# A decoder step in split fp32: the feed-forward's down operands loaded on ScalarE's queue, their low parts spread over two slots, and token sums ahead of the norm's root

## The chip, the cores and the metric

The kernel runs on one core of one Trainium2 chip, as one launch. Its time is the device time in microseconds: a median of 3466.89 over three runs (3462.76 to 3468.05). One further execution was profiled, and all rows here are from it. TensorE is written PE, VectorE DVE, ScalarE ACT, GpSimd POOL, SyncE SP, as the profile names them.

## The reference

One inference step of a two-layer decoder with width 1024 for a prompt of 1024 tokens and 8 x 8 sample tokens, everything in fp32. Layer 0 mixes tokens by dilated window attention and a state-space scan, layer 1 by window attention with sinks. The change lies in the feed-forward that follows in both layers:

```
for i in range(DEPTH):                      # DEPTH = 2
    h = rmsnorm(x, g_pre_mix[i])
    mix, ... = mixer_ab(h, ...) if i % 2 == 0 else mixer_c(h, ...)
    x = x + rmsnorm(mix, g_post_mix[i])
    hf = rmsnorm(x, g_pre_ffn[i])
    f = square(relu(hf @ w_ff1[i])) @ w_ff2[i]        # 1024 -> 4096 -> 1024
    x = x + rmsnorm(f, g_post_ffn[i])
    gate = sigmoid(rmsnorm(x, g_ple[i]) @ w_ple_gate[i])
    x = x + (p[i] @ w_ple[i]) * gate
```

The step also returns the caches, cut to their last rows; most of their bytes are copied from input to output in DRAM.

## The kernel before

**Products.** Tokens lie along the columns (1088 after padding, two halves of 544), features along the 128 partitions. Every fp32 operand is split into a high part (rounded) and a low part (the rest), and one fp32 product is three matmuls (high x high, low x high, high x low). The feed-forward's two matrix products are cut 2 x 2 and done with seven block products instead of eight, in the order M1, M2, M6, M5, M7, M3, M4 (line 82). Weights come in slots of 1 MB: 16 *up* slots per layer (the first two plain with four products, 14 fast with seven) and 16 *down* slots, two to a *down block*. So a down block is 14 products of 24 matmuls, and the two slots s = 0 and s = 1 of a block share their seven right-hand operands.

**Who does what.** SP issues all transfers in the order of its program: weight slots (`feed_ff`, L414), the mixtures of the hidden activations into a DRAM tensor `hid` (`store_hid`, L676 to L680), their way back (`load_hid`, L686), a part of the cache copies (`copy_batch`, L427), and at the start of the down phase the old residual (L727, 4.5 MB, `x_keep`). GpSimd adds and splits the weights of each slot into a ring (`split_products`, L791 to L822). TensorE does the products (`product`, L1385). ScalarE rounds a loaded operand to its high part (`op_highs`, L1916), VectorE makes its low part (`op_lows`, L2666) and adds each product's PSUM half into the sum (`accumulate`, L2719 to L2723). The seven operands of block b + 1 are made while slot s = 1 of block b runs: high j when product j of that slot has freed the old operand, low j behind accumulation j. The loads go through two buffers in turn (`HID_RAW[j % 2]`), and SP issues load j once low part j - 2 is made.

**The start of the feed-forward.** The norm's inverse root isn't waited for by the first matmuls: the token combinations (`raw_t`, L2618, 16 of them, `lows_of_t`, L2625, 16) don't need it, and the results are multiplied by the root when they leave PSUM (L2612, L2631). On ScalarE the logs of three groups of sums and the root (L1510, L1515) stand ahead of four scaled copies (L1895) that the first sums read. The second plain slot's results are taken by `taken` (L2631) and mixed by `mixtures` (L2604 to L2607).

**The seam.** In the last up slot (15) ScalarE rounds operands 0 to 3 of down block 0 between the squares, and VectorE makes their low parts between the additions; operands 4 to 6 follow in block 0. Slot 15's own mixture, which operands of block 7 hold, stands at the slot's end.

Semaphores that the steps name: `op_made` counts low parts, `hid_in` landed loads, `hid_out` landed stores, `tq_raw` token sums, `prod` products, `b12_made` the four copies.

## Time and profile before

| what | value |
| --- | --- |
| median of three runs | 3466.89 us (3462.76 to 3468.05) |
| the profiled execution, its span | 3472.45 us, 3470.7 us |
| PE busy | 3137.5 us, 90% of the span |
| PE weight load, DVE, ACT, POOL busy | 86%, 52%, 30%, 46% |
| mean granted PE clock | 0.951 of full speed |
| up phase, layer 0, 1212.20 to 1475.14 us | PE busy 262.90 of 262.94 us |
| `tmp<-hid` loads | 112 of 544 KB |

A window row gives the busy time of each engine in a stretch, and the difference to the stretch's length is that engine's idle time. In a timeline the bracket behind a row is the idle time of the engine just before it and what ended it. Matmul ends are modelled, so a window's PE time can be too high by a little where matmuls overlap.

### The profile page before, as it was taken

The page shows a single profiled execution, that of the slowest core. Times are in us where ns is not written, and L with a number is a line of the kernel's source. Part 1 is how long each engine was busy: PE and PEld are TensorE (multiplying, and loading weights), DVE is VectorE, ACT ScalarE, POOL GpSimd, SP SyncE. Part 2 cuts the span into 40 slices and gives each one's busy share as a digit, 9 for nine tenths or more (in the row PEclk, how much of TensorE's full clock was granted, in tenths as well). Part 3 has the DMA queues.
Part 4 walks back from the last instruction along what each step waited for, and adds up shares of the span by engine and source line. Part 5 has one row for each costly group of instructions (what it writes and reads, how often), then busy time and mean ns, then how long its engine had stood idle before and what let it go on. Part 6 is the DMA issues. An engine that isn't in the chain of part 4 may idle for free.

```text
span 3470.7 us, 57005 instructions
## 1 busy us (share of the span) xinstructions
PE 3137.5 (90%) x22561; PEld 2992.8 (86%) x22561; DVE 1810.9 (52%) x2207; ACT 1056.0 (30%) x2112; POOL 1590.9 (46%) x946
## 2 busy tenths in 40 slices
PE   5999999995799899989998999897988998799988
PEld 4998998983598799989998899787978997799978
DVE  7625013034644755566766551573375555576654
ACT  3107035062143422221113430692252222111151
POOL 2220220210011599978996222100237998799821
PEclk8999999987799999999999999997999999899999
DMA  2321320348621245557554021002124555644311
GB/s 102 111 85 45 119 88 23 125 149 317 276 93 54 102 171 200 193 177 255 179 182 148 25 101 37 30 0 85 37 99 166 200 197 191 219 138 143 118 37 64
DMA packets 137369, 440.97 MB, mean 127 GB/s; under 512 B 21049, under 2 KB 40697, under 8 KB 114041
## 3 DMA queue, kind: packets, MB, share of 16 engines
q1 hardware_dynamic: 137224, 438.97, 35.6%
q8 instruction: 100, 1.64, 0.2%
q14 instruction: 45, 0.36, 0.0%
HBM read 327.37 MB, written 169.98 MB: 143 GB/s over the span
## 4 chain that ended last, share of the span: by engine, by line
PE 66%; DVE 15%; DMA 7%; ACT 6%; issue 4%; SPq 1%; ACTq 0%; DVEq 0%
PE psum L1385 25%; PE psum L977 21%; PE psum L1002 7%; DMA tmp<-hid 4%; PE psum L915 3%; PE psum L1049 3%; DVE tq L2666 3%; PE psum L1074 2%; PE psum L949 2%; DVE xa L2723 1%; DMA v_sb<-in_v_seen 1%; PE psum L1060 1%; DVE xa L2618 1%; DVE rs L2042 1%; ACT pr L1588 1%
## 5 line engine op out<-in xcount | busy, mean ns | idle before, releaser
L791 POOL CAST w_hi<-w_raw 128x2048 fp32r<-128x2048 f32 x49 | 99.6, 2033 | 1596.1 <-PE psum L977 965.6
L1385 PE MATMUL psum<-tq,w_ring 128*128 128x272 f32 x5088 | 664.4, 291 | 64.5 <-DVE xa L2723 34.5
L1385 PEld LDWEIGHTS psum<-tq,w_ring 128*128 128x128 f32 x5088 | 653.0, 190 | 70.0 <-DVE xa L2723 38.0
L1385 PE MATMUL psum<-h_lo,w_ring 128*128 128x272 f32 x3200 | 491.3, 291 | 16.3 <-DVE xa L2723 12.5
L799 POOL TENSOR_TENSOR w_ring<-w_raw,w_ring 128x1024 fp32r<-128x1024 f32 x240 | 467.5, 1948 | 19.2
L1385 PEld LDWEIGHTS psum<-h_lo,w_ring 128*128 128x128 f32 x3200 | 438.5, 191 | 22.7 <-DVE xa L2723 17.6
L2723 DVE TENSOR_TENSOR xa<-xa,psum 128x1088 f32<-128x1088 f32 x208 | 266.5, 1281 | 170.7 <-PE psum L1385 169.7
L2167 DVE TENSOR_TENSOR sm<-psum,mask 128x512 f32<-128x512 f32 (+1 forms) x160 | 94.4, 590 | 462.8 <-PE psum L1049 458.5
L1385 PE MATMUL psum<-h_hi,w_ring 128*128 128x272 f32 x1792 | 303.5, 292 | 30.2 <-ACT xa L1933 16.1
L977 PE MATMUL psum<-h_hi,w_hi 128*128 128x364 f32 x1392 | 309.3, 331 | 5.5 <-DVE h_lo L2032 5.5
L798 POOL CAST w_ring<-w_raw 128x1024 fp32r<-128x1024 f32 x240 | 262.5, 1094 | 109.3 <-PE psum L1385 78.8
L1385 PEld LDWEIGHTS psum<-h_hi,w_ring 128*128 128x128 f32 x1792 | 257.9, 192 | 31.6 <-ACT xa L1933 16.6
L977 PE MATMUL psum<-h_lo,w_hi 128*128 128x364 f32 x1104 | 245.4, 331 | 5.5 <-DVE h_hi L2072 5.5
L977 PEld LDWEIGHTS psum<-h_hi,w_hi 128*128 128x128 f32 x1392 | 244.3, 190 | 5.9 <-DVE h_lo L2032 5.7
L792 POOL TENSOR_TENSOR w_lo<-w_raw,w_hi 128x2048 fp32r<-128x2048 f32 x49 | 235.8, 4812 | 3.9
L1916 ACT ACTIVATE tq<-tmp 128x1088 fp32r<-128x1088 f32 x64 | 71.4, 1115 | 467.8 <-PE psum L1385 277.0
L1002 PE MATMUL psum<-w_hi,h_hi 128*128 128x256 f32 x648 | 185.5, 286 | 20.9 <-DVE h_lo L2032 19.2
L977 PEld LDWEIGHTS psum<-h_lo,w_hi 128*128 128x128 f32 x1104 | 192.5, 189 | 6.2 <-DVE h_hi L2072 5.8
L977 PE MATMUL psum<-h_hi,w_lo 128*128 128x364 f32 x864 | 191.7, 330 | 0.0
L1002 PE MATMUL psum<-w_hi,h_lo 128*128 128x256 f32 x648 | 184.2, 284 | 0.0
L2666 DVE TENSOR_TENSOR tq<-tmp,tq 128x1088 fp32r<-128x1088 f32 x64 | 129.7, 2028 | 71.9 <-ACT tq L1916 71.8
L1002 PE MATMUL psum<-w_lo,h_hi 128*128 128x256 f32 x576 | 163.7, 284 | 0.0
(365 smaller groups left out, 5902.2 us busy)
## 6 DMA issues: line engine op xcount, KB each, us to landing
w_raw<-in_wall SPq DMA_DIRECT2D x109, 1024.0 KB, 5.0
tmp<-hid SPq DMA_DIRECT2D x112, 544.0 KB, 3.8
kt_sb<-in_kt_seen SPq DMA_DIRECT2D x8, 2304.0 KB, 11.7
hid<-tmp SPq DMA_DIRECT2D x16, 1088.0 KB, 4.2
hid<-rs SPq DMA_DIRECT2D x32, 544.0 KB, 5.1
hid<-xa SPq DMA_DIRECT2D x16, 1088.0 KB, 4.2
va<-in_v_seen SPq DMA_DIRECT2D x8, 1152.0 KB, 12.8
v_sb<-in_v_seen SPq DMA_DIRECT2D x8, 1152.0 KB, 13.9
```

The costliest lines, as they stand in the source:

```text
L791: step(pool.tensor_copy(high[:, 0:n], raw[:, 0:n]))
L792: pool.tensor_tensor(low[:, 0:n], raw[:, 0:n], high[:, 0:n].bitcast(F32), ALU.subtract).then_inc(split, 1)
L798: step(pool.tensor_copy(hi, src))
L799: return pool.tensor_tensor(lo, src, hi.bitcast(F32), ALU.subtract)
L915: mm = pe.matmul(UNIT[m][:, c, :], w[:, kc, m * P:m * P + P], x[:, kc, c * CH:(c + 1) * CH], start=kc == 0 and w is WH and x is XH, stop=k ...
L977: mm = pe.matmul(UNIT[s][:, c, :], w[:, kc, cols], x[:, kc, c * CH:(c + 1) * CH], start=first, stop=last)
L1002: mm = pe.matmul(psum[:, 3 * s + c, 0:256], x[:, kc], w[:, kc, :], start=kc == 0 and x is XH and w is WH, stop=kc == KC - 1 and x is XL)
L1049: mm = pe.matmul(psum[:, k % 2, hh * 256:hh * 256 + nk * P], staged[:, h, :], K[:, kt], start=True, stop=True)
L1385: mm = pe.matmul(psum[:, bank + 2 * m + c, 0:QUARTER], w[:, kc, m * P:m * P + P], x[:, kc, c * QUARTER:(c + 1) * QUARTER], start=fresh and ...
L2167: dve.tensor_tensor(out, psum[:, k % 2, :].rearrange("p (h c) -> p h c", h=2)[:, :, 0:nk * P], m.unsqueeze(1).broadcast_to([P, 2, nk * P]) ...
L2666: dve.tensor_tensor(DOWN_FLAT[j][1], HID_RAW[j % 2], DOWN_FLAT[j][0].bitcast(F32), ALU.subtract).then_inc(op_made, 1)
L2723: ins = dve.tensor_tensor(out, out, src, ALU.subtract if name in ("M5", "M3") else ALU.add)
```

## The change

Four things change.

- The loads of the down operands are issued by ScalarE (`act.dma_start` in a new `load_hid`) and not by SP. From block 1 on there are three buffers: the two halves of `TMP` and `rs2`, the latter for operand 6. The first block uses two free pieces of `XA` as well, its loads 0 and 1 are issued one up slot earlier, and 2 to 5 in the last up slot.
- The low parts are spread: 0 to 4 are made in slot s = 1 behind accumulations 0, 1, 2, 4, 5, and 5 and 6 in the following s = 0 behind accumulations 1 and 3. In the first block low parts 4, 5, 6 stand behind accumulations 0, 1, 3, and the last hidden mixture behind accumulation 2, where it stood at the end of the last up slot.
- Eight of the sixteen token sums are put ahead of the norm's root on VectorE, and the four copies that they read ahead of the last log on ScalarE. The first mixture follows the first low parts, `taken` is split, and GpSimd's first product split waits for the layer's twelfth token sum.
- SP no longer waits for low parts. One cache copy batch moves to before the store of up slot 14, another behind the down loop; the 4.5 MB load is cut in eight, two pieces before the loop and one in each turn.

```diff
+        HID_RAW = [TMP[:, b, 0:PADS].rearrange("p (s n) -> p s n", s=2) for b in range(2)] \
+            + [rs2[:, 0:PADS].rearrange("p (s n) -> p s n", s=2), XA[:, 4:6, first], XA[:, 6:8, first]]
+        def raw_at(j, first_block):
+            return (3, 4, 0, 1, 3, 4, 0)[j] if first_block else (0, 1, 0, 1, 0, 1, 2)[j]
@@ SP, end of the up phase and down phase
                 feed_ff(16, 0)
+                copy_batch(6, 0)
                 store_hid(14, 0)
                 feed_ff(17, 1)
-                sp.wait_ge(hid_out[0], houts[0].at)
-                sp.wait_ge(hid_out[1], houts[1].at)
-                load_hid(0, 0)
-                load_hid(0, 1)
-                for j in range(2, 6):
-                    sp.wait_ge(op_made, ops.at + j - 1)
-                    load_hid(0, j)
                 feed_ff(18, 0)
                 store_hid(15, 1)
...
-                sp.dma_start(XDL, x_keep).then_inc(x_in, 16)
-                copy_batch(6, 0)
+                load_old(6)
+                load_old(7)
+                feed_ff(19, 1)
+                with turns(sp, 6, {wmd: 10, stored: n_copies[1]}) as i:
+                    feed_ff(i * 2 + 20, 0)
+                    load_old(i)
+                    copy_batch(i, 1)
+                    feed_ff(i * 2 + 21, 1)
                 copy_batch(7, 0)
-                with turns(sp, 6, {wmd: 10, ops: 7, stored: n_copies[1]}) as i:
-                    feed_ff(i * 2 + 20, 0)
-                    block_loads(i + 2, i * 2 + 21)
-                    copy_batch(i, 1)
@@ GpSimd, ahead of the first fast slot
+                    pool.wait_ge(tq_raw, 16 * layer + 12)
@@ ScalarE
                 log_of_sums(1)
+                act.wait_ge(sq_made, squ.at)
+                act.wait_ge(x_out, X_OUT[layer])
+                for k in range(4):
+                    act.activation(XA[:, k, second], XA[:, k, second], ACT.Copy, scale=G[:, layer, 2, k:k + 1]).then_inc(b12_made, 1)
                 log_of_sums(2)
...
+                    if last_slot:
+                        act.wait_ge(hid_out[0], hout[0].add(48))
+                        load_hid(0, 2, True)
+                        load_hid(0, 3, True)
+                        for j in (4, 5):
+                            act.wait_ge(op_made, ops.at + j - 3)
+                            load_hid(0, j, True)
+                        op_highs((2, 3))
...
+                def next_highs(b, after=True):
                     for j in range(7):
                         act.wait_ge(prod, prd.at + 7 + j + 1)
-                        op_highs((j,))
+                        op_highs((j,), False)
+                        if j < 4:
+                            act.wait_ge(op_made, ops.at + j + 1)
+                            load_hid(b, j + 2)
+                        elif j == 4 and after:
+                            act.wait_ge(op_made, ops.at + 5)
+                            load_hid(b + 1, 0)
+                    if after:
+                        act.wait_ge(op_made, ops.at + 6)
+                        load_hid(b + 1, 1)
+                        act.wait_ge(op_made, ops.at + 7)
+                        load_hid(b + 1, 6)
@@ VectorE, down phase
-                op_lows((4,))
-                accumulate(0, True, {0: lambda: op_lows((5,)), 1: lambda: op_lows((6,))})
-                every = {j: (lambda j=j: op_lows((j,))) for j in range(7)}
-                accumulate(1, True, every)
+                accumulate(0, True, {**lows_behind({0: 4, 1: 5, 3: 6}, True), 2: last_mixtures})
+                here, next_slot = {1: 5, 3: 6}, {0: 0, 1: 1, 2: 2, 4: 3, 5: 4}
+                accumulate(1, True, lows_behind(next_slot))
...
-                    accumulate(0, False)
-                    accumulate(1, False, every)
+                    accumulate(0, False, lows_behind(here))
+                    accumulate(1, False, lows_behind(next_slot))
```

VectorE at the start of the feed-forward before: the root's consumers L2612 come first, then a mixture (L2604 to L2607), then twelve token sums.

```order
L2612 SCALAR_TENSOR_TENSOR tmp<-psum,sq 128x1092 x2
L2604 TENSOR_TENSOR rs<-tmp 128x544
L2605 TENSOR_TENSOR rs<-tmp,rs 128x544
L2606 TENSOR_TENSOR tmp<-tmp 128x544
L2607 TENSOR_TENSOR sq<-tmp,rs 128x544
L2618 SCALAR_TENSOR_TENSOR xa<-xa,param 128x544 x12
L2625 TENSOR_TENSOR tq<-xa,tq 128x544 x4
```

VectorE at the same place now (`L2641` is the token sum, `L2667` the root's first consumer, `L2648` a low part, `L2654` taking a result from PSUM):

```order
L2641 SCALAR_TENSOR_TENSOR xa<-xa,param 128x544 x8
L2667 SCALAR_TENSOR_TENSOR tmp<-psum,sq 128x1092 x2
L2641 SCALAR_TENSOR_TENSOR xa<-xa,param 128x544 x4
L2648 TENSOR_TENSOR tq<-xa,tq 128x544 x4
L2633 TENSOR_TENSOR rs<-tmp 128x544
L2634 TENSOR_TENSOR rs<-tmp,rs 128x544
L2635 TENSOR_TENSOR tmp<-tmp 128x544
L2636 TENSOR_TENSOR sq<-tmp,rs 128x544
L2641 SCALAR_TENSOR_TENSOR xa<-xa,param 128x544 x4
```

Eight token sums now stand ahead of the root's consumers, and the mixture behind the first low parts.

SP at the start of layer 1's down phase before: `L686` is a load of a hidden operand (five of block 1), `L727` the whole residual, `L427` the cache copies of batches 6 and 7. The loop with the weight slots and the loads of block 2 begins behind them.

```order
L686 DMA tmp<-hid 128x2x544 x5
L727 DMA xd_late<-x_keep 128x8736
L427 DMA out_oks<-in_kt_seen 512x1x120
L427 DMA out_ovs<-in_v_seen 120x512
L427 DMA out_oks<-in_kt_seen 512x1x504
L427 DMA out_ovs<-in_v_seen 120x512
L427 DMA out_ovs<-in_v_seen 384x1x512
L427 DMA out_oks<-in_kt_seen 512x1x120
L427 DMA out_ovs<-in_v_seen 120x512
L427 DMA out_oks<-in_kt_seen 512x1x504
L427 DMA out_ovs<-in_v_seen 120x512
L427 DMA out_ovs<-in_v_seen 384x1x512
```

SP at the same place now: `L691` is the last part of slot 15's store, `L715` is an eighth of the residual, `L425` a weight slot.

```order
L691 DMA hid<-sq 128x544
L715 DMA xd_late<-x_keep 128x1092 x2
L425 DMA w_raw<-in_wall 128x2048
L117 UNCONDITIONAL_BRANCH
L117 ISA
L425 ISA
L425 DMA w_raw<-in_wall 128x2048
L715 ISA
L715 DMA xd_late<-x_keep 128x1092
```

The loads of hidden operands are gone from SP, and no cache copy stands between the up phase and the loop.

ScalarE at the end of a turn of the down loop before: three roundings (`L1916`), of operands 4 to 6, each behind a wait (`L1915`) for its product and its load.

```order
L1916 ACTIVATE h_lo<-tmp 128x1088
L1956 REGISTER_ALU
L1915 REGISTER_ALU
L1916 ACTIVATE h_lo<-tmp 128x1088
L1956 REGISTER_ALU
L1915 REGISTER_ALU
L1916 ACTIVATE h_lo<-tmp 128x1088
```

ScalarE at the same place now, with the last three loads of the turn (`L1909`), each behind a wait:

```order
L1973 REGISTER_ALU
L1916 ACTIVATE h_lo<-tmp 128x1088
L1973 REGISTER_ALU
L1915 ISA
L1916 ACTIVATE h_lo<-sq 128x1088
L1982 REGISTER_ALU
L1909 ISA
L1909 DMA tmp<-hid 128x2x544
L1984 REGISTER_ALU
L1909 ISA
L1909 DMA sq<-hid 128x2x544
```

Each load now stands in the stream of roundings; the last two of a turn, into `tmp` and `sq`, follow the last rounding and are for the block after next.

## Rows read from the trace of the kernel before

**Rows 1.** The page, the chain that ended last: its shares by line.

```profile
PE psum L1385 25%; PE psum L977 21%; PE psum L1002 7%; DMA tmp<-hid 4%; PE psum L915 3%; PE psum L1049 3%; DVE tq L2666 3%; PE psum L1074 2%; PE psum L949 2%; DVE xa L2723 1%; DMA v_sb<-in_v_seen 1%; PE psum L1060 1%; DVE xa L2618 1%; DVE rs L2042 1%; ACT pr L1588 1%
```

**Rows 2.** Windows: length, busy us of PE, PEld, DVE, ACT, POOL; clock; DMA share.

```profile
1163.30:1212.20 48.90, 36.07 (x272) 35.41 (x270) 46.20 (x48) 18.68 (x30) 30.54 (x19) 0.89 0.21 78
2569.90:2622.00 52.10, 35.91 (x273) 35.25 (x271) 49.33 (x48) 18.76 (x30) 31.92 (x21) 0.90 0.20 74
1475.14:1561.44 86.30, 70.97 (x506) 69.81 (x505) 57.12 (x41) 18.62 (x21) 64.54 (x44) 0.90 0.54 177
2885.01:2971.61 86.60, 68.98 (x507) 67.65 (x506) 57.16 (x41) 19.34 (x22) 75.18 (x50) 0.90 0.57 185
1561.44:1832.90 271.46, 258.28 (x2018) 253.89 (x2017) 189.47 (x127) 46.56 (x43) 248.44 (x169) 1.00 0.59 203
2971.61:3260.10 288.49, 260.03 (x2018) 256.08 (x2017) 189.98 (x127) 46.47 (x43) 248.10 (x169) 0.96 0.49 162
```

**Rows 3.** Timeline, DVE, a steady down block: start, length, line, operation.

```profile
1684.21 3.41 DVE L2666 TENSOR_TENSOR tq<-tmp,tq 128x1088 fp32r<-128x1088 f32 x1
...
1706.54 1.29 DVE L2723 TENSOR_TENSOR xa<-xa,psum 128x1088 f32<-128x1088 f32 x1 [0.50 <-PE psum L1385]
1709.55 1.29 DVE L2723 TENSOR_TENSOR xa<-xa,psum 128x1088 f32<-128x1088 f32 x1 [1.73 <-PE psum L1385]
...
1728.92 3.40 DVE L2666 TENSOR_TENSOR tq<-tmp,tq 128x1088 fp32r<-128x1088 f32 x1
```

**Rows 4.** Timeline, PE, the same block.

```profile
1695.63 3.27 PE L1385 MATMUL psum<-h_lo,w_ring 128*128 128x272 f32 x24 [0.48 <-DVE xa L2723]
...
1703.12 9.31 PE L1385 MATMUL psum<-tq,w_ring 128*128 128x272 f32 x72 [1.21 <-DVE xa L2723]
```

**Rows 5.** Waits over four down blocks, 1639.5 to 1818.4: us, times, longest.

```profile
ACT tq L1916 <- DMA tmp<-hid: 25.8, 8, 3.5
```

**Rows 6.** DMA view of `hid`: issue ns; landing us.

```profile
L686 SPq DMA_DIRECT2D tmp<-hid x112: 367/373/1245, 1490.8 to 3259.0; - x112
...
DMA to landing us min/median/max: 3.6/4.3/24.2
```

**Rows 7.** The page, groups of instructions: the roundings.

```profile
L1916 ACT ACTIVATE tq<-tmp 128x1088 fp32r<-128x1088 f32 x64 | 71.4, 1115 | 467.8 <-PE psum L1385 277.0
```

**Rows 8.** Timeline, PE, layer 1, block 2.

```profile
3022.26 5.67 PE L1385 MATMUL psum<-tq,w_ring 128*128 128x272 f32 x24 [17.43 <-DVE xa L2723]
```

**Rows 9.** Timeline, SP, layer 1, a weight slot behind copies.

```profile
2997.99 8.05 SPq L414 DMA_DIRECT2D w_raw<-in_wall  x1
```

**Rows 10.** Timeline, PE, the seam of layer 0.

```profile
1497.93 1.28 PE L1385 MATMUL psum<-h_hi,w_ring 128*128 128x272 f32 x4 [7.61 <-ACT xa L1933]
...
1511.34 4.78 PE L1385 MATMUL psum<-tq,w_ring 128*128 128x272 f32 x24 [2.36 <-DVE xa L2691]
```

**Rows 11.** Timeline, DVE, the start in layer 0.

```profile
1163.32 2.50 DVE L2612 SCALAR_TENSOR_TENSOR tmp<-psum,sq 128x1092 f32<-128x1092 f32 x2 [12.32 <-ACT sq L1515]
1167.00 1.38 DVE L2604 TENSOR_TENSOR rs<-tmp 128x544 f32<-128x544 f32 x1 [1.18 <-ACT tmp L1878]
...
1171.19 1.02 DVE L2607 TENSOR_TENSOR sq<-tmp,rs 128x544 f32<-128x544 f32 x1
1172.13 9.46 DVE L2618 SCALAR_TENSOR_TENSOR xa<-xa,param 128x544 f32<-128x544 f32 x12
1181.51 2.62 DVE L2625 TENSOR_TENSOR tq<-xa,tq 128x544 fp32r<-128x544 f32 x4
1184.06 5.72 DVE L2618 SCALAR_TENSOR_TENSOR xa<-xa,param 128x544 f32<-128x544 f32 x4
...
1191.09 5.20 DVE L2625 TENSOR_TENSOR tq<-xa,tq 128x544 fp32r<-128x544 f32 x4
```

**Rows 12.** Timeline, ACT, the four copies.

```profile
1166.87 2.65 ACT L1895 ACTIVATE xa<-xa,param 128x544 f32<-128x544 f32 x4
```

**Rows 13.** Timeline, POOL, after the first split.

```profile
1185.35 1.07 POOL L798 CAST w_ring<-w_raw 128x1024 fp32r<-128x1024 f32 x1 [12.00 <-PE psum L1405]
```

More of the change, by code:

```diff
@@ L743, in _ @@
                 fed[0] = W_GATE[layer]
-                xin.add(16)
+                xin.add(128)
                 xm.add(24)
@@ L2701, in _ @@
                 up_fast(1, last_slot=True)
-                hout[1].add(48)
                 def quad(hs, i, j):
```

113 lines of the change are left out of this document (60 added, 53 removed).

## The prediction

> **What bounds the kernel now.** I read the table of windows first, then the waits and the timelines inside the windows that lose time. The chain that ended last is two thirds TensorE, and 4% of the span is the load of hidden products `tmp<-hid` [rows 1], which a TensorE-bound stage would hide. The windows [rows 2] show where. Row one and two are the feed-forward's start in layer 0 and 1 (from the norm's root to product M7 of the first fast slot), three and four the seam (last up slot and down block 0), five and six the rest of the down blocks up to block 7's first product. TensorE is busy 36.07 of 48.90 us and 35.91 of 52.10 at the starts, so it idles 12.8 and 16.2; 15.3 and 17.6 at the seams; 13.2 and 28.5 in the blocks. The six windows hold all that this change can give.
>
> In a steady block the unhindered spacing of products is 3.01 us (1709.55 less 1706.54, [rows 3]), 14 of them 42.1. The low part of product 1 is made at 1684.21 and the next block's at 1728.92: a block takes 44.7. The reader sees the missing 2.5 in three places. TensorE waits 0.48 and 1.21 for VectorE's accumulation [rows 4]; the 3.41 us low of [rows 3] stands ahead of such an accumulation; and ScalarE, which must round each product's sum first, waits for the load (8 times, 25.8 us in four blocks, [rows 5]). Two buffers serve seven loads, so each load starts only when the low part two products before it is made, and the lows crowd one slot.
>
> **Steady blocks.** The change issues the load from ScalarE right after it sees that the buffer is free, uses three buffers, and makes lows 5 and 6 in the following slot. Seven issues of 0.37 us [rows 6] and seven roundings of 1.12 [rows 7] are 10.4 of ScalarE's 42: hidden. A load then has one product less to wait and lands 4.3 us (median, [rows 6]) after issue, while its product is due a whole slot (21 us) after its rounding may start. So what is left on the path is VectorE: 14 accumulations of 1.29 plus seven lows; only a low of 3.41 still overruns a product (1.29 + 3.41 against 3.01, with one product of slack already in PSUM's two halves). I leave 0.2 to 0.4 us a block for it, 2.8 per layer with the first turn's restart.
> Blocks 1 to 6 at 42.14 are 252.8. Layer 0: 271.46 - 252.8 = 18.6, plus block 7's first wait of about 1.2 (the size of [rows 4]), less 2.8: 17.0. Layer 1: 288.49 - 252.8 = 35.7, plus 1.2, less 2.8: 34.1. Layer 1's extra 17 is one wait of 17.43 [rows 8]: SP, with the 4.5 MB load of x_keep and two cache copies just issued, needed 8.05 us to issue a mere weight slot [rows 9], and the loads of block 2 stood behind it. In the new order the copies go elsewhere, x_keep comes in eight pieces, and ScalarE's queue has neither ahead of the loads. GpSimd sets the floor under this: 248.4 busy in 271.46 [rows 2] is 41.1 a block, 1 us under TensorE's 42.1. Bounds: all of TensorE's idle, 13.2 + 28.5 = 41.7, is not even the end, since the window row counts matmuls that overlap; 54.3 + 2.4 by the product spacing is. Below: the layer-1 gap alone, 17. I take **51**.
>
> **Seams.** Slot 15 and block 0 are 21 products, 63.2 us of 86.3 and 86.6. Before, ScalarE rounds the first loads in the middle of slot 15, with squares behind them: TensorE waits 7.61 for a ScalarE copy, then 2.36 for VectorE, and the 24 matmuls after it take 4.78 where 72 in a steady block take 9.31 [rows 10, 4], that is 1.7 of low clock. After: products 0 and 1 are loaded a slot early, so slot 15 runs unhindered, 21.1. Loads 2 to 5 are issued behind slot 15's sixth product, its VectorE add and its square, at t = 20.8 from the slot's start (18.1 + 0.7 + 0.7 + 0.7 and the issues); they land at 25 to 32; two roundings of 1.1 and two lows of 1.3 to 3.4 put the third product at 31.3 where it is due at 27.1: a wait of 4.2, then 1.7 of low clock. The last hidden mixture now stands behind accumulation 2 of block 0, 5 us of VectorE work as at a start (1167.00 to 1172.2, [rows 11]), of which PSUM's slack of a product hides 3: about 2. Block 0's second slot must be fed with seven lows: 1.5. Sum 21.1 + 21.1 + 4.2 + 1.7 + 2 + 21.1 + 1.5 = 72.7, gain 13.6 in layer 0. In layer 1 a copy batch now stands on SP ahead of slot 14's store, and the store can land up to 6 us later (a backlogged weight issue is 8.05, [rows 9]), still about when load 2 is issued; I take 12. Sum **25.6**, bounds 5 (load 2 late by ten more in each) to 46 (no loss).
>
> **Starts.** From the root (1163.32) to the second mixture's end VectorE has no idle to speak of, and M7 starts after it. Eight of the sixteen token sums go ahead of the root: before it VectorE waits 12.32 for ScalarE [rows 11]. Twelve take 9.46, so eight are 6.3 us off the path. Against it: ScalarE's four copies (2.65, [rows 12]) must come first, since the sums read them, and delay the last log by up to 2.65 if its sum isn't late anyway; I take 0.4. And GpSimd's first split now waits for the twelfth sum and shifts by some 10 us. It had 12.00 of idle behind it waiting for TensorE [rows 13], so GpSimd stays in time by 2, but its work now lies beside VectorE's lows: four cost 2.62 in the clear and 5.20 beside GpSimd, four sums 5.72 instead of 3.15 [rows 11]. One or two such groups more cost 2.6 each. Gain 0.7 to 5.9 a layer, I take 3.5: **7** together. Bounds -6 to 29 (TensorE's whole idle there, 12.8 + 16.2).
> The Trainium skill ("SBUF — State Buffer", section "Who interferes with whom") says that a VectorE operation with two SBUF inputs and a GpSimd operation that reads SBUF exclude each other. By it the moved split would be paid in full at both groups, and the starts would give 1.4 instead of 7; the measured 5.20 against 2.62 bears it out in size, but which operations will meet isn't in the trace.
>
> **Sum.** 51 + 25.6 + 7 = 83.6 off the profiled execution: 3472.45 - 83.6 = 3389 (its span is 3470.7, with 1.75 around it). It ran 5.6 above the median of 3466.89, so as a median 3383; I say **3384**.
>
> **Rivals.**
> (a) GpSimd becomes the bound. For: 41.1 us busy a block, and when the block shortens, more of VectorE's two-input operations fall beside its own. Against: it waits for TensorE now. At 43.5 a block (41.1 + two collisions of 1.2) six blocks are 261: layer 0 gives 10.5, layer 1 27.5, the sum is 71: 3396.
> (b) The loads gain nothing in steady blocks, because they share the transfer engines with weights and copies whoever issues them, and land late. For: a landing of up to 24.2 us [rows 6] and a DMA share of 0.59 [rows 2]. Then the 18.6 of each layer stays, and 17 + 25.6 + 7 = 50 is left: 3417. The Trainium skill has this as a rule ("DMA: Bandwidth & Descriptors", section "Issuing engines are not separate DMA queues"): another issuer saves the issuing time alone. The trace agrees that issuing is small, 0.37; but the 17.43 wait hung on an issue that took 8.05 behind a backlog, which the rule doesn't price.
> (c) The copy batch ahead of slot 14's store makes load 2 late by some 6 to 7 in each seam: 13 of the 25.6 lost, 3397.
> (d) Slower: ScalarE takes over SP's blocked issue. SP's 8.05 shows that an issue into a backlog holds its engine; on ScalarE seven of them stand in line with seven roundings. At a mean of m us an issue a block takes 7 (m + 1.12). The other gains (17 + 32.6) are used up when twelve blocks lose 4.1 each, at 48.9 us, m = 5.9. At 7.0, a block of 56.8, the time is 3467 + 145 - 50 = 3562. Against: 112 loads on SP had a median of 0.373 and a longest issue of 1.245 [rows 6], in the same stretches.
>
> **Chances.** Forecast 0.57, (a) 0.15, (b) 0.15, (c) 0.07, (d) 0.04, nothing visible (the waits replaced one for one) 0.02. About 0.2% is what a measurement of this kernel tells from no change, 7 us. Faster 0.93, same 0.03, slower 0.04. The forecast's own range, from the terms' bounds taken half way, is 3360 to 3400; (b) lies above it, so the range is 3358 to 3420.
>
> **What would show it.** Right: TensorE's waits of 0.48 and 1.21 per block and the 17.43 gone, the low-to-low distance 42.2 to 42.6, ScalarE waiting for products and not for `tmp<-hid`; seams of 71 to 76; eight sums ahead of the root on VectorE, and M7 some 42 to 48 us after it. Wrong: GpSimd without a wait and blocks above 43 (a), ScalarE still idle for loads (b), a wait of over 8 at the third product of block 0 (c), issue rows above 1 us on ScalarE's queue (d).

## The result, and the profile after

The changed kernel takes 3432.51 us (median of four runs, 3429.84 to 3435.40), the kernel before, measured with it, 3467.30. The ratio is 0.9903, with a 95% interval of 0.9885 to 0.992: faster by 34.8 us. The forecast was 83.6, and 3432.5 lies above the range of 3358 to 3420.

The profiled span went from 3470.7 to 3432.9 us. I took the start of the first matmul of each slot from both timelines; since both kernels issue the same 10080 matmuls in the fast up slots and the down phase, in the same order, the differences can be laid beside the terms of the forecast. A start runs here from the end of the norm's root on ScalarE to the first matmul of up slot 3, a seam from up slot 15 to down block 1, and the wait runs from the start of the last down matmul to the first product of the embedding that follows (0.3 us more than TensorE's idle time there).

| saved, us | layer 0 | layer 1 | forecast |
| --- | --- | --- | --- |
| start | -3.3 | 0.2 | 3.5 and 3.5 |
| up phase, to slot 15 | 0.0 | 0.0 | 0 |
| seam | 10.2 | -0.7 | 13.6 and 12 |
| blocks 1 to 7 | 11.4 | 37.6 | 17.0 and 34.1 |
| wait behind the down phase | -3.8 | -9.7 | 0 |
| everything else | -4.1 (both layers) | | 0 |

They add up to 37.8, the difference of the spans. The blocks came out near the forecast in sum (49.0 against 51), though not by layer; starts and seams gave 6 where 32.6 were forecast; and 13.5 are paid at a place that the forecast left out.

The windows of the changed kernel answer to [rows 2] in the same order: starts, seams, blocks 1 to 6. The last two are block 7 with the wait behind it.

```profile
1163.40:1215.32 51.92, 38.61 (x273) 37.74 (x271) 48.60 (x40) 15.87 (x26) 40.63 (x24) 0.87 0.19 72
2556.56:2608.41 51.85, 38.38 (x273) 37.51 (x271) 48.53 (x40) 15.87 (x26) 40.73 (x24) 0.86 0.19 72
1478.47:1554.60 76.13, 68.12 (x507) 67.25 (x506) 59.17 (x41) 17.87 (x20) 68.58 (x45) 0.93 0.66 233
2871.49:2958.81 87.32, 68.11 (x507) 67.16 (x505) 55.36 (x41) 18.66 (x21) 73.17 (x50) 0.90 0.63 219
1554.60:1815.33 260.73, 254.53 (x2018) 253.11 (x2016) 180.50 (x127) 45.08 (x41) 249.64 (x169) 1.00 0.62 212
2958.81:3215.47 256.66, 254.38 (x2018) 253.08 (x2017) 180.83 (x127) 45.83 (x42) 245.93 (x165) 1.00 0.51 164
1815.33:1868.00 52.67, 45.71 (x336) 45.30 (x337) 31.71 (x23) 9.72 (x9) 39.97 (x21) 0.93 0.28 103
3215.47:3268.99 53.52, 42.41 (x336) 42.22 (x337) 39.71 (x25) 11.21 (x11) 44.48 (x25) 0.92 0.21 73
```

And these two last stretches in the kernel before:

```profile
1832.90:1882.43 49.53, 44.37 (x338) 43.72 (x336) 33.26 (x22) 8.33 (x8) 38.68 (x21) 0.97 0.52 182
3260.20:3309.65 49.45, 44.38 (x339) 43.72 (x337) 33.23 (x22) 8.28 (x8) 38.68 (x21) 0.97 0.20 69
```

The blocks were 271.46 and 288.49 us and are 260.73 and 256.66; TensorE idles 6.2 and 2.3 in them. GpSimd's column is what to look at: 249.64 busy of 260.73 in layer 0. Against 248.44 of 271.46 its work is the same and its slack is gone. Block 7 with its wait got longer by 3 and 4 us, though its products take 5.6 us less in layer 1 than in the kernel before. In most slots in the middle of the phase nothing holds TensorE; two slots of layer 0 begin 21.07 us apart, without a wait:

```profile
1684.21 12.22 PE L1377 MATMUL psum<-tq,w_ring 128*128 128x272 f32 x96
...
1705.28 12.22 PE L1377 MATMUL psum<-tq,w_ring 128*128 128x272 f32 x96
```

What ends that wait shows on GpSimd's timeline in layer 1: the last operation of the last weight split, then, behind 7.49 us for a load that SP issues only when that split is done, the four that split the embedding's slots.

```profile
3244.57 1.30 POOL L790 TENSOR_TENSOR w_ring<-w_raw,w_ring 128x512 fp32r<-128x512 f32 x1
3253.36 2.01 POOL L782 CAST side_hi<-w_raw 128x2184 fp32r<-128x2184 f32 x1 [7.49 <-DMA w_raw<-in_wall]
3255.45 4.88 POOL L783 TENSOR_TENSOR side_lo<-w_raw,side_hi 128x2184 fp32r<-128x2184 f32 x1
3260.39 2.84 POOL L782 CAST w_hi<-w_raw 128x2048 fp32r<-128x2048 f32 x1
3263.31 5.43 POOL L783 TENSOR_TENSOR w_lo<-w_raw,w_hi 128x2048 fp32r<-128x2048 f32 x1
```

And TensorE there:

```profile
3268.99 1.25 PE L969 MATMUL psum<-side_hi,w_hi 128*128 128x364 f32 x3 [11.11 <-POOL w_lo L783]
```

The same place in the kernel before, GpSimd's last split operation and its load, then TensorE:

```profile
3284.16 1.30 POOL L799 TENSOR_TENSOR w_ring<-w_raw,w_ring 128x512 fp32r<-128x512 f32 x1
3293.00 2.01 POOL L791 CAST side_hi<-w_raw 128x2184 fp32r<-128x2184 f32 x1 [7.55 <-DMA w_raw<-in_wall]
...
3309.65 0.77 PE L977 MATMUL psum<-side_hi,w_hi 128*128 128x364 f32 x3 [1.38 <-DVE xa L2723]
```

There the chain of load and splits (3285.46 to 3308.51) ends when TensorE's last down product does, so it cost nothing.

The start answers to [rows 11]. On VectorE, after:

```profile
1157.62 5.66 DVE L2641 SCALAR_TENSOR_TENSOR xa<-xa,param 128x544 f32<-128x544 f32 x8 [6.54 <-ACT xa L1866]
1163.40 2.50 DVE L2667 SCALAR_TENSOR_TENSOR tmp<-psum,sq 128x1092 f32<-128x1092 f32 x2
...
1176.75 7.43 DVE L2641 SCALAR_TENSOR_TENSOR xa<-xa,param 128x544 f32<-128x544 f32 x4
...
1185.48 6.99 DVE L2648 TENSOR_TENSOR tq<-xa,tq 128x544 fp32r<-128x544 f32 x4
...
1193.04 5.90 DVE L2648 TENSOR_TENSOR tq<-xa,tq 128x544 fp32r<-128x544 f32 x4
...
1201.35 6.08 DVE L2648 TENSOR_TENSOR h_lo<-xa,h_hi 128x544 fp32r<-128x544 f32 x4 [1.78 <-ACT h_hi L1882]
```

The eight early sums take 5.66 and are done when the root is. But the four last sums take 7.43 where they took 5.72, and three groups of low parts 6.99, 5.90 and 6.08 where a clear one takes 2.62. GpSimd's row says why: its first split, held for the twelfth sum, starts at 1168.76, and with the next slot's split behind it GpSimd works on until 1211 beside them with one gap of 0.52, and its first operation takes 4.28 where it took 1.29 before.

```profile
1168.76 4.28 POOL L807 TENSOR_TENSOR w_sum<-w_raw 128x512 f32<-128x512 f32 x1 [27.33 <-DVE xa L2641]
```

The seam of layer 1 fails on SP, which now issues a batch of cache copies ahead of slot 14's store. The rows are the batch's end and the store's first two pieces:

```profile
2875.28 5.21 SPq L438 DMA_DIRECT2D out_ovs<-in_v_seen  x2
2880.55 6.35 SPq L687 DMA_DIRECT2D hid<-tmp  x1
2886.95 3.32 SPq L690 DMA_DIRECT2D hid<-rs  x1
```

ScalarE's loads of operands 2 and 3 wait for that store (the rows from 2902.77), and the rounding for the loads:

```profile
2902.77 0.90 ACTq L1909 DMA_DIRECT2D tmp<-hid  x2
...
2907.19 1.11 ACT L1916 ACTIVATE tq<-tmp 128x1088 fp32r<-128x1088 f32 x1 [14.19 <-DMA tmp<-hid]
```

TensorE, at the third product of block 0:

```profile
2913.70 8.48 PE L1377 MATMUL psum<-tq,w_ring 128*128 128x272 f32 x48 [12.81 <-DVE xa L2751]
```

This is rival (c)'s mechanism, in one layer out of two: the wait is 12.81 where layer 0 has 3.59.

### The profile page after: what moved, and what is told of

It is laid out like the page before. It is cut to its first block, busy times and chain, and to the rows that moved or that the text cites. A ratio compares the mean times of both kernels' runs of the same rounds, so it can differ in the third digit from the quotient of the medians.

```text
span 3432.9 us, 57042 instructions
## 1 busy us (share of the span) xinstructions
PE 3136.8 (91%) x22561; PEld 2997.4 (87%) x22561; DVE 1810.6 (53%) x2207; ACT 1054.1 (31%) x2112; POOL 1607.3 (47%) x946
## 4 chain that ended last, share of the span: by engine, by line
PE 62%; DVE 11%; POOL 11%; ACT 5%; DMA 5%; issue 4%; SPq 1%; ACTq 0%; DVEq 0%; POOLq 0%
PE psum L969 21%; PE psum L1377 21%; PE psum L994 7%; POOL w_ring L790 5%; PE psum L907 3%; PE psum L1041 3%; POOL w_ring L789 3%; PE psum L1066 2%; PE psum L941 2%; DMA v_sb<-in_v_seen 1%; DMA tmp<-hid 1%; DVE tq L2648 1%; PE psum L1052 1%; ACT pr L1580 1%; POOL w_raw L813 1%
## 5 line engine op out<-in xcount | busy, mean ns | idle before, releaser
L790 POOL TENSOR_TENSOR w_ring<-w_raw,w_ring 128x1024 fp32r<-128x1024 f32 x240 | 488.9, 2037 | 19.2
L1377 PEld LDWEIGHTS psum<-h_hi,w_ring 128*128 128x128 f32 x1792 | 255.8, 191 | 10.1 <-DVE xa L2654 10.0
L1916 ACT ACTIVATE tq<-tmp 128x1088 fp32r<-128x1088 f32 x60 | 66.9, 1116 | 432.9 <-PE psum L1377 283.1
L1538 ACT ACTIVATE xa<-psum 128x1092 f32 (+1 forms) x36 | 39.0, 1084 | 397.5 <-PE psum L969 397.5
## 6 DMA issues: line engine op xcount, KB each, us to landing
kt_sb<-in_kt_seen SPq DMA_DIRECT2D x8, 2304.0 KB, 11.4
```

Of the source, the lines that this page charges most:

```text
L790: return pool.tensor_tensor(lo, src, hi.bitcast(F32), ALU.subtract)
L1377: mm = pe.matmul(psum[:, bank + 2 * m + c, 0:QUARTER], w[:, kc, m * P:m * P + P], x[:, kc, c * QUARTER:(c + 1) * QUARTER], start=fresh and ...
```

## The experiments

The table gathers what the runs left, all in us and read as above. "Down" is the sum of blocks 1 to 7 and the wait behind them. The medians below the first two were taken later, on several chips, each with its own runs of the kernel before, 3468.9 to 3471.7.

| kernel | median | start 0, 1 | seam 0, 1 | blocks 1-6: 0, 1 | wait 0, 1 | down 0, 1 |
| --- | --- | --- | --- | --- | --- | --- |
| before | 3467.3 | 59.4, 62.5 | 86.3, 86.6 | 271.5, 288.6 | 1.7, 1.7 | 321.0, 338.0 |
| changed | 3432.5 | 62.6, 62.3 | 76.1, 87.3 | 260.7, 256.7 | 5.5, 11.4 | 313.4, 310.2 |
| no split wait | 3435.2 | 61.8, 61.9 | 76.1, 87.3 | 260.9, 254.8 | 5.5, 14.5 | 314.7, 311.9 |
| copies behind stores | 3431.6 | 62.6, 62.4 | 82.0, 78.3 | 261.0, 256.1 | 5.5, 14.5 | 314.9, 313.2 |
| early embedding load | 3422.8 | 62.5, 62.3 | 74.0, 87.3 | 260.7, 256.0 | 7.4, 10.3 | 310.1, 308.6 |
| loads on SP | 3425.6 | 62.6, 62.4 | 75.3, 85.1 | 259.8, 259.7 | 8.7, 8.5 | 310.5, 310.2 |
| lows in one slot | 3458.4 | 62.6, 62.3 | 75.6, 87.3 | 282.2, 274.5 | 2.3, 1.7 | 329.5, 323.9 |
| lighter splits | 3434.1 | 62.5, 62.3 | 71.2, 87.9 | 268.2, 263.8 | 1.7, 1.8 | 317.1, 311.8 |
| before, SP part alone | 3473.8 | 59.4, 60.8 | 86.1, 88.1 | 269.7, 269.8 | 14.0, 14.3 | 327.2, 327.6 |
| combined | 3414.9 | 62.1, 61.9 | 74.8, 76.8 | 260.4, 258.9 | 1.7, 5.8 | 305.2, 306.7 |
| copies early | 3409.8 | 62.2, 61.9 | 74.2, 76.8 | 256.1, 256.2 | 7.9, 10.5 | 306.3, 308.7 |
| both | 3411.4 | 61.5, 61.9 | 76.4, 76.8 | 256.2, 260.3 | 5.8, 1.7 | 304.0, 307.5 |

Executions of one kernel differ by up to 23 us here, and the root of layer 0 lay between 1160.4 and 1170.9 in these profiles, with the same work before it, so differences of a few us are read from the stages and not from the medians.

**The start: without GpSimd's wait.**

```diff
-                    pool.wait_ge(tq_raw, 16 * layer + 12)
```

> The changed kernel without GpSimd's wait for the twelfth token sum, so the first product split starts as early as before the change. Theory A (the wait moved 14 us of GpSimd work into VectorE's chain behind the root, where the last four sums took 7.43 us and the low parts 6.99, 5.90 and 6.08): the first fast slot's M7 comes 44 to 47 us behind the root's first consumer instead of 51.9, in both layers, and slot 3 starts 5 to 8 us earlier per layer; the whole is 10 to 15 us faster than the changed kernel's 3432.5, some 3418 to 3423. Rival B (the collisions only move: the eight early sums now lie beside the split and end later than the root): the sums take 8 to 10 us instead of 5.66, M7 stays at 50 to 52, and the time stays within 4 us of 3432.5.

Rival B. VectorE's rows in layer 1:

```profile
2557.75 12.70 DVE L2640 SCALAR_TENSOR_TENSOR xa<-xa,param 128x544 f32<-128x544 f32 x8 [6.47 <-ACT xa L1865]
2570.48 2.50 DVE L2666 SCALAR_TENSOR_TENSOR tmp<-psum,sq 128x1092 f32<-128x1092 f32 x2
...
2582.22 2.86 DVE L2640 SCALAR_TENSOR_TENSOR xa<-xa,param 128x544 f32<-128x544 f32 x4
...
2586.39 2.62 DVE L2647 TENSOR_TENSOR tq<-xa,tq 128x544 fp32r<-128x544 f32 x4
```

The last sums and the low parts are clear again (2.86, 2.62), but the eight early sums, which now lie beside the split, take 12.70 instead of 5.66 and hold the root's consumer until 2570.48, 7 us behind the root. Slot 3 starts 0.8 and 0.4 us earlier. The time, 3435.2 (3425.9 to 3441.8), is no other.

**The start without the first split's reads,** in the changed kernel without its wait and in the kernel before. GpSimd writes zeros into the ring in place of splitting slot 2's weights, so that slot's products are changed.

```diff
+                if few:
+                    step(pool.memset(hi.bitcast(F32), 0.0))
+                    return pool.memset(lo.bitcast(F32), 0.0)
```

> The changed kernel without GpSimd's wait, and with the first fast slot's weight split replaced by writes of zeros into the ring (so slot 2's products are not the reference's, and GpSimd reads nothing there). Theory A (the early sums' gain was taken by the collision of GpSimd's first split with VectorE, wherever it lies): the eight early sums take 5.6 to 5.8 us instead of 12.70, and slot 3 starts 54 to 58 us behind the end of the root on ScalarE, instead of 61.8 and 61.9 with the split and no wait. Rival B (something else bounds the start, ScalarE's roundings or the products): slot 3 stays at 60 to 62.

> The kernel before with the same replacement of the first fast slot's split by writes of zeros. Theory A (the early sums are worth their 6 us once the split is out of the way): slot 3 starts 57 to 61 us behind the root, 3 to 6 us later than in the changed kernel with the same replacement. Rival B (the order of the sums is worth nothing): both start slot 3 within 1.5 us of each other.

With one execution of each, the first holds: slot 3 starts 54.1 and 54.0 us behind the root, 8 less. The second fails, and the other way round: in the kernel before it is 51.5 and 51.4, where it was 59.4 and 62.5 with the split. So the old order gains more from the replacement, and ends up 2.5 us ahead. The changed order's VectorE rows and one of GpSimd's:

```profile
1155.93 5.66 DVE L2646 SCALAR_TENSOR_TENSOR xa<-xa,param 128x544 f32<-128x544 f32 x8 [6.33 <-ACT xa L1871]
...
1183.93 0.72 DVE L2659 SCALAR_TENSOR_TENSOR xa<-psum,sq 128x544 f32<-128x544 f32 x1 [1.38 <-PE psum L1402]
1188.15 5.72 DVE L2653 TENSOR_TENSOR h_lo<-xa,h_hi 128x544 fp32r<-128x544 f32 x4 [3.49 <-ACT h_hi L1887]
```

```profile
1188.76 1.32 POOL L812 TENSOR_TENSOR w_sum<-w_raw 128x512 f32<-128x512 f32 x1 [1.79 <-DMA w_raw<-in_wall]
```

The last taking of a plain result (1183.93) waits 1.38 for TensorE's last plain product, and the low parts behind it 3.49 for a rounding on ScalarE, which stands behind that result and behind a copy that waits 1.59 for TensorE's first fast product. In the old order, rows of the same place, nothing waits:

```profile
1167.87 8.43 DVE L2624 SCALAR_TENSOR_TENSOR xa<-xa,param 128x544 f32<-128x544 f32 x12
...
1186.74 2.62 DVE L2631 TENSOR_TENSOR tq<-xa,tq 128x544 fp32r<-128x544 f32 x4
1189.28 2.63 DVE L2631 TENSOR_TENSOR h_lo<-xa,h_hi 128x544 fp32r<-128x544 f32 x4
```

Counted from the root's first consumer (1161.93 and 1161.26), these last low parts begin at 26.2 in the changed order and at 28.0 in the old one, in both layers. So of the 6 us taken off VectorE's path 1.8 are left there; TensorE's products hold back the rest. Then the changed order loses them again: its low parts lie beside the split of the next slot, which was not replaced, and take 5.72 and 4.85 in the two layers against 2.63 and 2.62. In the old order it is GpSimd that pays at this place, 5.64 for the operation that takes 1.32 in the changed one:

```profile
1188.07 5.64 POOL L821 TENSOR_TENSOR w_sum<-w_raw 128x512 f32<-128x512 f32 x1 [1.77 <-DMA w_raw<-in_wall]
```

What the order would be worth beside no split at all, no run shows; by these rows it had no more than 1.8 us ahead of that collision.

**The seam: copies behind the stores.**

```diff
                 feed_ff(16, 0)
-                copy_batch(6, 0)
...
                 feed_ff(19, 1)
+                copy_batch(6, 0)
```

> The changed kernel with cache copy batch 6 behind the up phase (ahead of the down loop, as it stood before) and not ahead of slot 14's store. Theory A (in layer 1 the batch held SP so that the store was issued at 2880.55 instead of about 2871 to 2873, the loads of operands 2 and 3 with it, and TensorE waited 12.81): that wait falls to about 3.6, as in layer 0, the seam of layer 1 takes 76 to 79 us instead of 87.3, and the whole is 6 to 11 us faster, 3421 to 3427 (some of it given back at the end of the down phase where TensorE waits for GpSimd's splits). Rival B (the store was late because of the bytes already in the queues, not because of its place): the wait stays above 10 and the time within 3 us of 3432.5.

The seam of layer 1 fell by 9.1, as A has it: the store's pieces are issued in 0.40 and 0.47 us where they took 6.35 and 3.32, and the wait at the third product is 1.86 instead of 12.81.

```profile
2883.82 0.40 SPq L687 DMA_DIRECT2D hid<-tmp  x1
...
2908.12 6.28 PE L1377 MATMUL psum<-tq,w_ring 128*128 128x272 f32 x48 [1.86 <-DVE xa L2751]
```

But the gain was given back: 5.9 in layer 0, where the copies now meet the loads of block 1 (TensorE waits 4.37 in slot 17), and 3.1 in the wait behind the down phase. The median stayed (3431.6). A's sum missed, its place was right.

**The issuer: loads on SP.** The loop's loads go from ScalarE back to SP, with their waits and buffers.

```diff
-                            act.wait_ge(op_made, ops.at + j + 1)
-                            load_hid(b, j + 2)
...
+                    for j in range(4):
+                        sp.wait_ge(op_made, ops.at + j + 1)
+                        load_hid(i + 1, j + 2)
+                    sp.wait_ge(op_made, ops.at + 5)
+                    load_hid(i + 2, 0)
+                    feed_ff(i * 2 + 20, 0)
```

> The changed kernel with the loads of the down loop issued by SP again, from the same three buffers, with the same waits and the same spread of the low parts, each ahead of the weight slot that it could wait behind. Theory A (the buffers and the spread gave the steady blocks their 42.1 us, the issuer only the gap of layer 1): the steady blocks stay at 42.1 to 42.4, and the time is within 8 us of 3432.5, with any loss at the start of layer 1's down phase where the copies hold SP. Rival B (the issuer matters in every block, since SP's program makes loads wait behind weight slots): blocks of 43 to 44.7, 15 to 30 us slower, 3448 to 3462.

Theory A: most steady slots stay at 21.07, and the down stretch is 310.5 and 310.2 against 313.4 and 310.2. SP's issues of these loads, from the view of DMA issues by line and tile:

```profile
L724 SPq DMA_DIRECT2D tmp<-hid x80: 367/373/400, 1536.1 to 3208.0; - x80
```

No issue of these 80 held SP longer than 0.40 us. ScalarE as issuer gains nothing here.

**The spread: lows in one slot.**

```diff
-                here, next_slot = {1: 5, 3: 6}, {0: 0, 1: 1, 2: 2, 4: 3, 5: 4}
+                here, next_slot = {}, {j: j for j in range(7)}
```

> The changed kernel with all seven low parts of a steady block made in slot s = 1 again, behind accumulations 0 to 6, and none in the following slot; buffers, loads and issuer as in the change. Theory A (the spread is what took VectorE's overruns out of the blocks): blocks 1 to 6 take 263 to 270 us instead of 260.7 and 256.7, the time is 5 to 15 us longer, 3437 to 3447. Rival B (three buffers and loads a product earlier did it, the spread nothing): blocks 1 to 6 stay within 2 us per layer, and the time within 4 us of 3432.5.

Theory A, and more than it said: 21.5 and 17.8 us in blocks 1 to 6. A middle block takes 44.4 (slots 22 and 23 of layer 0, 21.58 and 22.81), which is the 44.7 of the kernel before less 0.3. On VectorE accumulation and low part alternate every 3.7 to 4.5 us, where a product takes 3.01:

```profile
1627.81 1.27 DVE L2755 TENSOR_TENSOR xa<-xa,psum 128x1088 f32<-128x1088 f32 x1
1629.79 2.62 DVE L2697 TENSOR_TENSOR tq<-tmp,tq 128x1088 fp32r<-128x1088 f32 x1 [0.70 <-ACT tq L1916]
1632.33 1.27 DVE L2755 TENSOR_TENSOR xa<-xa,psum 128x1088 f32<-128x1088 f32 x1
1634.27 1.81 DVE L2697 TENSOR_TENSOR tq<-tmp,tq 128x1088 fp32r<-128x1088 f32 x1 [0.67 <-ACT tq L1916]
1636.01 1.27 DVE L2755 TENSOR_TENSOR xa<-xa,psum 128x1088 f32<-128x1088 f32 x1
```

So the spread is worth 2.2 us a block, and third buffer and issuer together 0.3. The rest of the loss, 11.6 and 7.1, is in slot 29, where the last loads meet the copies behind the loop.

**The gap of layer 1: the SP part alone,** in the kernel before.

```diff
-                sp.dma_start(XDL, x_keep).then_inc(x_in, 16)
-                copy_batch(6, 0)
-                copy_batch(7, 0)
+                load_old(6)
+                load_old(7)
...
+                    load_old(i)
                     copy_batch(i, 1)
                 ops.add(7)
+                copy_batch(6, 0)
+                copy_batch(7, 0)
```

> The kernel before with one part of the change alone: the old residual loaded in eight pieces, two ahead of the down loop and one per turn, and cache copy batches 6 and 7 behind the loop; the loads of the down operands stay on SP with two buffers, in SP's order. Theory A (the 17.43 us wait of layer 1 came from what stood on SP ahead of block 2's loads, not from who issues them): blocks 1 to 6 of layer 1 take 270 to 273 us instead of 288.6, layer 0 stays at 271, and the time is 12 to 18 us shorter than before, 3449 to 3456. Rival B (it took the other queue): the wait stays above 10 and the time within 5 us of 3467.

Theory A at its place: blocks 1 to 6 of layer 1 fell to 269.8 (slot 19 from 41.18 to 22.17) with the loads still on SP and two buffers. Its sum missed again: the copies behind the loop made the embedding's load late, 17.00 us of wait on GpSimd, and TensorE's waits went from 1.7 to 14.0 and 14.3. The time did not move, 3473.8, ratio 1.0007 (0.9993 to 1.0021).

**The wait behind the down phase: an early load, and a lighter GpSimd.**

```diff
+                sp.wait_ge(w_made, wmd.at + 5)
+                load_slot(w_raw, 2048, W_PLE[layer], raw_in)
                 copy_batch(7, 0)
...
-                load_slot(w_raw, SLOT, W_PLE[layer], raw_in)
+                sp.dma_start(w_raw[:, 2048:SLOT], a["wall"][W_PLE[layer], :, 2048:SLOT]).then_inc(raw_in, 16)
```

> The changed kernel with the first 2048 columns of the embedding slot that follows the down phase loaded as soon as slot 30's weights are split, and only its last 136 columns behind the product that still uses that place (before: all 2184 columns there). Theory A (the 5.16 and 11.11 us for which TensorE waits for GpSimd behind the down phase are a chain: the last split, then 7.5 us of load, then 16 us of splitting): the chain loses 4 to 7.5 us in each layer, the waits become 0 to 1.5 and 3 to 5, and the whole is 9 to 14 us faster, 3418 to 3424. Rival B (GpSimd is late because it has too much to do in the down phase, and the load hides beside its last splits): the waits fall by less than 2 each, and the time stays within 4 us of 3432.5.

Inconclusive as meant: the small piece stood on SP behind a 1 MB load, and GpSimd could go on only 7.45 us after its issue in layer 0, so the chain kept its load and the waits are 7.4 and 10.3. The time, 3422.8, lies in A's range, but not by A's reason. The copies, now held until slot 30 is split, no longer meet block 7's loads: slots 29 and 30 of layer 0 lost 4.5 and 5.2 us before, of which slot 25 (25.26 us instead of 21.28) and the longer wait take back six, so that the down stretches are 3.3 and 1.6 shorter. The rest of the 9.7 is spread over the seam of layer 0 (2.1) and stages that the edit doesn't touch.

```diff
-                step(pool.tensor_tensor(q[1], q[0], q[1], ALU.subtract))
+                if u < UP_SLOTS:
+                    step(pool.tensor_tensor(q[1], q[0], q[1], ALU.subtract))
```

> The changed kernel with one of GpSimd's weight subtractions left out in the down slots (the second of each slot, 1.28 to 2.2 us; the products that use it get other weights, so this part of the computation is changed). Theory A (GpSimd has no wait left in the down blocks and slips behind, and TensorE pays at the end: 12.0 us of lead in layer 1 where it had 22.8): the wait behind the down phase falls in layer 1 from 11.4 to 5 or 6, where the load of the next slot, started by a product, bounds it, and stays at 5.5 in layer 0; the time is 5 to 9 us shorter, 3423 to 3428. Rival B (the load and the split behind the last product alone set it): both waits stay within 1 us.

Both waits vanished, to 1.7 and 1.8, more than A said; so GpSimd's lag is what TensorE waits for there, though longer blocks help GpSimd too. For the time did not fall (3434.1): blocks 1 to 6 grew by 7.4 and 7.1. Slot 29 alone, where the last loads come late, holds 4.9 and 4.5 of that; and most steady slots take 21.6 where they took 21.1, 43.2 a block. GpSimd's work in blocks 1 to 6 of layer 0, by the windows:

```profile
1546.55:1814.71 268.16, 260.13 (x2018) 255.41 (x2016) 199.09 (x127) 45.05 (x41) 226.55 (x157) 0.99 0.64 216
```

It is 226.55 of 268.16 us, and GpSimd waits for TensorE again (32.6 us where it was 1.1); its operations now keep step with the products, and low parts on VectorE meet one in every block. That the step is the reason for the longer slots is argued, not shown.

**Putting them together.** The first of three doesn't hold GpSimd, loads the embedding slot early in two pieces, and puts batches 6 and 7 behind those loads.

```diff
-                copy_batch(6, 0)
...
+                sp.wait_ge(w_made, wmd.at + 5)
+                load_slot(w_raw, 2048, W_PLE[layer], raw_in)
+                sp.wait_ge(prod, prods.at + N_DOWN - 6)
+                sp.dma_start(w_raw[:, 2048:SLOT], a["wall"][W_PLE[layer], :, 2048:SLOT]).then_inc(raw_in, 16)
+                sp.wait_ge(w_made, wmd.add(10))
+                load_slot(w_raw1, 2048, W_PLE[layer] + 1, raw1_in)
+                copy_batch(6, 0)
                 copy_batch(7, 0)
```

> The changed kernel with three edits: GpSimd without its wait for the token sums, the embedding slot's first 2048 columns loaded once slot 30 is split and the last 136 ahead of the next slot's load (in the run before they stood behind it and landed 7.45 us after issue), and cache copy batches 6 and 7 behind these loads. Theory A (the gain that was missing is at these places): starts 7.4 us shorter in each layer, the seam of layer 1 at 76 to 79 instead of 87.3, block 7 of layer 0 at 42 to 43 instead of 47.2, the waits behind the down phase 0 to 3 and 5 to 10 since GpSimd slips; the time 3398 to 3410. Rival B (the gains are given back where TensorE waits for GpSimd, one for one): those waits grow to 10 and 20, and the time is 3415 to 3430.

3414.9 (ratio 0.984, 0.9822 to 0.9858), above A's 3398 to 3410. The seam of layer 1 and the waits came as A has them, the starts did not, and the stretch behind the wait grew by 4.9 us in layer 1, where the copies now stand on SP ahead of the gate's weights: GpSimd waits 23.74 us for that load.

The next moves batch 6 to the start of the up phase, behind up slot 1's store, and the others back behind the loop:

```diff
                 store_hid(1, 1)
+                copy_batch(6, 0)
```

> The changed kernel without GpSimd's wait for the token sums, with the embedding slot loaded in two pieces (2048 columns once slot 30 is split, ahead of the last cache copies; 136 columns ahead of the next slot's load), and with cache copy batch 6 behind up slot 1's store, at the start of the up phase, where TensorE has no wait. Theory A (the seam of layer 1 and block 7 of layer 0 lose to copies; elsewhere the copies cost nothing): seam of layer 1 76 to 79 us, block 7 42 to 43 in both layers, up phase within 1 us of 252.5, the stretch behind the last wait of layer 1 at 161 to 164 where the combined kernel had 168.8; the time 3406 to 3414. Rival B (the copies cost the same wherever they stand, or GpSimd's lag takes the gain): up phase 5 or more longer, or waits behind the down phase of 10 and more, 3418 to 3430.

3409.8 (5 runs, 3405.4 to 3411.0), ratio 0.9815 (0.9802 to 0.9829): the fastest of the table, 61.9 us under the kernel before on its chip, where the changed kernel was 34.8 under it. The time is A's, but of the waits behind the down phase, 7.9 and 10.5, one is as long as B feared. The up phase took the copies for 0.0 and 1.0 us.

The last keeps batch 6 there and lets the copies behind the loop follow the embedding's loads:

```diff
                 load_slot(w_raw, 2048, W_PLE[layer], raw_in)
-                copy_batch(7, 0)
-                copy_batch(6, 1)
-                copy_batch(7, 1)
...
                 load_slot(w_raw1, 2048, W_PLE[layer] + 1, raw1_in)
+                copy_batch(7, 0)
+                copy_batch(6, 1)
+                copy_batch(7, 1)
```

> The kernel of the run before (no wait of GpSimd for the sums, batch 6 behind up slot 1, the embedding slot in two pieces), with the last three copy batches behind the loads of the embedding slots and not between them. Theory A (in the run before the waits of 7.94 and 10.50 behind the down phase were set by these copies ahead of the last loads): those waits fall to 1.7 to 3 and 4 to 7, the stretch behind them in layer 1 grows by at most 4, and the time is 4 to 10 us below 3409.8, some 3400 to 3406. Rival B (they were set by GpSimd's lag alone): the waits fall by less than 1.5 each, and the time stays at 3408 to 3412.

3411.4 (3405.8 to 3417.3), no different. The waits fell by 2.1 and 8.8, to 5.8 and 1.7, more than B allows and not to A's values (1.7 to 3 and 4 to 7); blocks 1 to 7 grew by 7.6 in layer 1; the down stretch moved from 306.3 and 308.7 to 304.0 and 307.5. In all eight kernels of the table that have the spread, ScalarE's or SP's loads and GpSimd's full work, the changed one among them, it lies between 304 and 315, however it is divided between blocks and wait, and GpSimd is busy 290 us of it in the changed kernel (245.93 + 44.48 in layer 1).

## Why the prediction was wrong

**Steady blocks: right in size, half right in cause.** A middle block takes 42.1 us (slots 20 and 21 of layer 0: 21.07 each), and 49.0 of 51 came. That the sum is so near is in part luck: layer 0 gave 5.6 less than forecast, since slots 29 and 30 take 25.6 and 26.3 us where the copies behind the loop meet block 7's loads, and layer 1 gave 3.5 more, since block 7 gained 5.6 there where 1.2 were put down. The spread of the low parts gave 2.2 of the 2.5 us a block. The forecast named both the new order on SP and ScalarE's queue for the layer-1 gap; the queue gave nothing, and the gap went when residual and copies left the place ahead of block 2's loads.

**Rival (b) and its rule.** The Trainium skill ("DMA: Bandwidth & Descriptors", section "Issuing engines are not separate DMA queues") says that another issuer saves only the issuing time. The run with the loads on SP agrees (3425.6, not slower than 3432.5, with issues of 0.37). The rival inferred from it that steady blocks would stay at 44.7; they did not, since the spread doesn't depend on the issuer.

**Starts: the step that failed is the gain of 3.5 a layer.** The measured gains are -3.3 and 0.2, outside its own 0.7 to 5.9. The kernel before had two colliding groups behind the root, and the forecast priced up to two more at 2.6 each; after the change there were four, at 4.6 (the last sums, 7.43 against 2.86), 4.4, 3.3 and 3.5 us by clear rows, and GpSimd worked beside them for 42 us. Without the hold the collision falls on the early sums, 7.0. And with the first split out of the way the order was only 1.8 us ahead and not 6.3 at the last low parts: the next bound, TensorE's products and ScalarE's rounding behind them, wasn't looked for. M7 came 51.9 us behind the root, where 42 to 48 were the sign of being right.

The Trainium skill ("SBUF — State Buffer", section "Who interferes with whom") puts the collision down to GpSimd's reads: an operation that only writes is exempt. The runs agree as far as they go: the eight sums take 12.70 beside the split, and 5.66 where GpSimd writes zeros, though those overlap only the last 1.6 us of the sums (1155.93 to 1161.6). In the kernel before with the zeros, four low parts, which read two operands in SBUF, take a clear 2.62 with such writes beside nearly all of it (from 1183.27). The first row is the changed order's, the others are the old one's:

```profile
1159.98 0.95 POOL L790 MEMSET w_ring<- 128x1024 f32 x1 [20.02 <-PE psum L912]
...
1182.94 2.62 DVE L2631 TENSOR_TENSOR tq<-xa,tq 128x544 fp32r<-128x544 f32 x4
1183.27 0.96 POOL L799 MEMSET w_ring<- 128x1024 f32 x1 [19.77 <-PE psum L1411]
```

**Seams: 10.2 of 13.6 in layer 0, -0.7 of 12 in layer 1.** "Still about when load 2 is issued" is the step that failed. In layer 1 the batch made the store late by some ten us, because SP's issues themselves took 5.21, 6.35 and 3.32; with the batch elsewhere the seam is 9.1 shorter. Rival (c) had this at 6 to 7 in both seams with a chance of 0.07. In layer 0 the wait at the third product is as forecast (3.59 against 4.2), and the 3.4 that are missing lie behind the last hidden mixture: TensorE waits 3.83 there, where about 2 were put down, and the 48 matmuls after it take 8.75 where 6.25 is clear, the first 4.1 us of them at a granted clock of 0.50.

**The term that was missing: behind the blocks.** "The six windows hold all that this change can give" is the step that failed here: the sum ended with block 7, and the wait behind it was put at nothing. The forecast knew that GpSimd had 41.1 us of work a block under TensorE's 42.1, and asked in rival (a) whether a block would stretch. It did not: GpSimd fell behind by its lead instead. Its last split ended 22.8 us ahead of TensorE's last down product in the kernel before, and 18.3 and 12.0 ahead in the changed one; the chain that follows needs 7.5 us of load and 15.4 of splitting, 22.9 in all, so it just fitted before and no longer does: less 12.0 of lead, 10.9 are left in layer 1, where TensorE waits 11.11. The forecast's (a) was the right rival with the wrong place, and with its price counted only inside the blocks.

**Together:** 83.6 forecast less 37.8 measured is 45.8: starts 10.1, seams 16.1, the wait 13.5, blocks 2, and 4.1 outside of all these stages, which no run explains (1.1 between the layers and 2.9 behind the last wait). Behind that wait of 11.11 the granted clock is 0.50, the lower level of 1.2 GHz, for the first 4.0 us; in the kernel before it is 1.00 there.

Two numbers of the forecast don't follow from its own rows, and neither decides anything: its bounds taken half way give 3359 to 3417 and not 3360 to 3400, and 4.3 us is the median landing of all transfers of `hid`, where the loads alone have 3.8.

## What to carry to other kernels

When a change makes the bounding engine faster, find the engine that feeds it ahead of time and follow its lead to the end of the phase: here a producer with 2% of slack did not stretch the steady state, it spent its lead, and the bill came at the first place where the consumer needed something new. Work that is moved to an idle stretch must be looked at for what runs beside it there, and for what is late next when it is gone; an order that freed 6 us on one engine brought the chain forward by 1.8 at most, and the next collision took more than that. Bulk copies cost where they stand ahead of something due on the same issuer, so put them where the bounding engine has no wait (0 to 1 us at the start of the up phase against 9 at the seam).

## What the hardware showed

- Issuing a transfer can hold the issuing engine: a store's issue took 6.35 us and a weight slot's 8.05 behind queued copies, against 0.40 for the same store without copies ahead of it and 0.37 for the loads in steady blocks.
- With one operation a slot less on GpSimd most steady slots took 21.6 us instead of 21.1, though GpSimd was busy 226.55 us instead of 249.64; the reason is open.
- A transfer of 136 columns issued 0.4 us behind one of 1 MB landed as late as that one: GpSimd, waiting for it, went on 7.45 us after its issue.
